# Expert gates as three bfloat16 parts instead of two scaled float16 parts

**Profiler page.** How to read it: one execution, slowest core, us unless ns; L and a number is a source line. 1 busy time by engine, 2 the same in 40 slices (tenths; PEclk the granted TensorE clock), 3 DMA queues, 4 the chain that set the end, 5 groups by cost and what they waited for, 6 DMA issues and landing times. The chain is left out here.

```text
span 1363.9 us, 25321 instructions
## 1 busy us (share of the span) xinstructions
PE 1322.4 (97%) x8825; PEld 1203.0 (88%) x8825; DVE 944.0 (69%) x1764; ACT 727.8 (53%) x1076; POOL 492.3 (36%) x276
## 2 busy tenths in 40 slices
PE   8999989999999999999999999999999999999997
PEld 7999889999999999998888888888788888999996
DVE  5778467999889557774666666666666667666665
ACT  5842465777777753334444444444454446444446
POOL 1001000878777866778878788100000000000000
PEclk8999999999999999999999999999999999999999
DMA  6349644666666665556777777766654225555552
GB/s 226 108 150 362 246 147 142 186 179 179 174 178 185 181 189 142 138 152 178 210 210 208 212 211 214 258 235 234 217 222 155 93 93 190 188 184 185 186 184 89
DMA packets 89805, 253.02 MB, mean 186 GB/s; under 512 B 41056, under 2 KB 57568, under 8 KB 62992
## 3 DMA queue, kind: packets, MB, share of 16 engines
q1 hardware_dynamic: 47712, 229.23, 48.0%
q0 software_dynamic: 42032, 22.99, 10.4%
HBM read 234.23 MB, written 17.96 MB: 185 GB/s over the span
## 5 line engine op out<-in xcount | busy, mean ns | idle before, releaser
L439 DVE TENSOR_TENSOR wlo<-raw,whi 128x1024 fp32r<-128x1024 f32 x412 | 502.8, 1223 | 178.8 <-ACT whi L426 163.5
L426 ACT ACTIVATE whi<-raw 128x1024 fp32r<-128x1024 f32 x412 | 434.7, 1058 | 329.3 <-PE ps L445 275.4
L404 POOL DMA_INDIRECT gates_dense<-gate,spot x256 | 480.7, 1878 | 198.9 <-issue 88.8
L443 PE MATMUL ps<-ahi,whi 128*128 128x256 f32 x1824 | 525.4, 288 | 8.1 <-DVE alo L520 4.5
L444 PE MATMUL ps<-alo,whi 128*128 128x256 f32 x1824 | 518.0, 284 | 0.0
L445 PE MATMUL ps<-ahi,wlo 128*128 128x256 f32 x1824 | 517.5, 284 | 0.0
L443 PEld LDWEIGHTS ps<-ahi,whi 128*128 128x128 f32 x1824 | 352.1, 193 | 14.3 <-issue 6.7
L444 PEld LDWEIGHTS ps<-alo,whi 128*128 128x128 f32 x1824 | 351.7, 193 | 0.9
L445 PEld LDWEIGHTS ps<-ahi,wlo 128*128 128x128 f32 x1824 | 351.6, 193 | 0.0
L443 PE MATMUL ps<-whi,phi 128*128 128x512 f32 x600 | 238.8, 398 | 4.6 <-DVE plo L1805 4.5
L445 PE MATMUL ps<-whi,plo 128*128 128x512 f32 x600 | 238.5, 397 | 0.0
(11 more groups left out here) (364 smaller groups left out, 1087.7 us busy)
## 6 DMA issues: line engine op xcount, KB each, us to landing
raw<-in_wts SPq DMA_DIRECT2D x205, 1024.0 KB
gates_dense<-pf POOLq DMA_DIRECT2D x4, 4096.0 KB, 30.0
gd<-gates_dense SPq DMA_DIRECT2D x22, 256.0 KB
gd<-gates_dense SPq DMA_DIRECT2D x10, 512.0 KB
gates_dense<-gate,spot POOLq DMA_INDIRECT x256
cst<-in_c POOLq DMA_DIRECT2D x1, 1216.0 KB, 6.2
xt<-in_x_tok SPq DMA_DIRECT2D x2, 512.0 KB, 4.6
raw<-in_wts SPq DMA_DIRECT2D x2, 512.0 KB, 8.3
```

Source lines behind the costliest of these rows:

```text
L404: pl.indirect_dma_start(out=dense, out_offset=bass.IndirectOffsetOnAxis(ap=spot[:, tb, h, k:k + 1], axis=0), in_=gate[:, tb, h, k:k + 1], ...
L426: nc.scalar.activation(whi[:, j, :], raw_tile(j // 2, j % 2), ACT.Copy).then_inc(s["w_hi"], 1)
L439: nc.vector.tensor_tensor(wlo[:, j, :], raw_tile(j // 2, j % 2), whi[:, j, :].bitcast(F32), ALU.subtract).then_inc(s["w_lo"], 1)
L443: nc.tensor.matmul(out_ap, wh, xh, start=first, stop=False, skip_group_check=True)
```

**Starting point.**

| what | us |
|---|---|
| median of 3 runs | 1380.73 (1365.71 to 1382.84) |
| the profiled execution | 1365.71 |
| its span in the trace | 1363.9 |
| PE busy | 1322.4 (97%) |
| PE weight loads busy | 1203.0 (88%) |
| VectorE (DVE) busy | 944.0 (69%) |
| ScalarE (ACT) busy | 727.8 (53%) |
| GpSimd (POOL) busy | 492.3 (36%) |

**Task.**

```python
def block(xb):                       # 128 tokens at a time, 8 heads
    ...
    top_s, top_pos = lax.top_k(cand, PEER_TOPK)
    idx = jnp.take_along_axis(cand_idx, top_pos, axis=-1)   # idx = key1 * 128 + key2
    gate = jax.nn.softmax(top_s, axis=-1)
    u = expert_down[idx]
    v = expert_up[idx]
    act = jax.nn.gelu(jnp.einsum("td,thkd->thk", xb, u).astype(jnp.float32), approximate=False)
    return jnp.einsum("thk,thkd->td", (gate * act).astype(v.dtype), v)
```

**Change tried.** Gates are split into three bfloat16 parts (a rounded copy, the rounded rest, and the rest of that) instead of two float16 parts of the gate times 2^15. The one-hots and the key operands become bfloat16 as well. The scale is gone from the split and from the multiply that applies the gates. Each token of a group has three accumulating matmuls instead of two.

```diff
-GATE_UP = 2.0 ** 15
...
-        kT = place("kT", [2, P], F16, at=aux)
-        gT = place("gT", [2, P], F16, at=aux)
-        iota = place("iota", [P, GT], F16, at=aux)
-        oh1 = place("oh1", [2, 2, SPLIT, GT], F16, at=aux)
+        kT = place("kT", [2, P], BF16, at=aux)
+        gT = place("gT", [3, P], BF16, at=aux)
+        grest = place("grest", [P], at=aux)
+        iota = place("iota", [P, GT], BF16, at=aux)
+        oh1 = place("oh1", [2, 3, SPLIT, GT], BF16, at=aux)
...
-        oh2 = place("oh2", [2, P, GT], F16, at=aux)
-        oheq = place("oheq", [2, SPLIT, GT], F16, at=aux)
+        oh2 = place("oh2", [2, P, GT], BF16, at=aux)
+        oheq = place("oheq", [2, SPLIT, GT], BF16, at=aux)
...
             def gate_group(j):
                 for t in range(GT):
-                    for part in range(2):
+                    for part in range(3):
                         m = tm(late(2 + j, SPLIT, base=t * SPLIT), oh2[:, j, :, t], oh1[:, j, part, :, t],
-                               start=part == 0, stop=part == 1)
+                               start=part == 0, stop=part == 2)
                 m.then_inc(s["g_ps"], 1)
...
-                    A(gT[:, 0, :], late(2, P, base=2 * P), ACT.Copy, scale=GATE_UP).then_inc(s["idxT_sb"], 1)
+                    A(gT[:, 0, :], late(2, P, base=2 * P), ACT.Copy).then_inc(s["idxT_sb"], 1)
...
-                V.tensor_tensor(oh1[:, j, :, :, :], oheq[:, j, :, :].unsqueeze(1).to_broadcast([P, 2, SPLIT, GT]),
-                                v.unsqueeze(2).to_broadcast([P, 2, SPLIT, GT]), ALU.mult).then_inc(s["oh1"], 1)
+                V.tensor_tensor(oh1[:, j, :, :, :], oheq[:, j, :, :].unsqueeze(1).to_broadcast([P, 3, SPLIT, GT]),
+                                v.unsqueeze(2).to_broadcast([P, 3, SPLIT, GT]), ALU.mult).then_inc(s["oh1"], 1)
...
-                V.scalar_tensor_tensor(v, v, 1.0 / GATE_UP, late(2 + n % 2, GT * SPLIT).rearrange("p (t e) -> p e t", t=GT),
-                                       ALU.mult, ALU.mult)\
+                V.tensor_tensor(v, v, late(2 + n % 2, GT * SPLIT).rearrange("p (t e) -> p e t", t=GT), ALU.mult)\
                  .then_inc(s["g_mul"], 1)
...
-            V.scalar_tensor_tensor(gT[:, 1, :], late(2, P, base=2 * P), GATE_UP, gT[:, 0, :], ALU.mult, ALU.subtract)
+            ch(V.tensor_tensor(grest[:, :], late(2, P, base=2 * P), gT[:, 0, :], ALU.subtract))
+            ch(V.tensor_copy(gT[:, 1, :], grest[:, :]))
+            ch(V.tensor_tensor(gT[:, 2, :], grest[:, :], gT[:, 1, :], ALU.subtract))
             V.tensor_copy(iota[:, :, :], b3(count[:, 0:P], GT)).then_inc(s["gate_parts"], 1)
```

More of the change, by code:

```diff
@@ L17 @@
 F32R = mybir.dt.float32r
-F16 = mybir.dt.float16
+BF16 = mybir.dt.bfloat16
 U32 = mybir.dt.uint32
@@ L108, in place @@
         def place(name, shape, dt=F32, at=None):
-            size = int(np.prod(shape)) * (2 if dt == F16 else 4)
+            size = int(np.prod(shape)) * (2 if dt == BF16 else 4)
             size = -(-size // 32) * 32
```

**Forecast.** TensorE was taken to bound the gated stage: four more matmuls a group at 71 ns, over 32 groups, add 9.1 us, with VectorE hidden. About 9 us on before's 1380.73 us gave 1389 us, range 1373 to 1396.

**After the run.** New time over old: 1.0058, so slower.

Over 20 runs each, the kernel after took 1375.32 us (median, 1372.98 to 1377.9) and the kernel before 1373.78 us (1360.33 to 1388.47). The ratio, taken over runs that lie within 1.5% of the fastest of their kernel, is 1.0058 with a 95% interval of 1.0038 to 1.0079: the change costs about 8 us, between 5 and 11. The plain medians differ by only 1.5 us, because half of the runs of before lie at 1379 us and above and none of after does. What sets the two kinds of runs apart is taken up with the last experiment.

What follows compares the result with a forecast made beforehand.

Steps and rivals of the forecast that it cites:

- What bounds the stage, and what the change costs: Gated stage: TensorE, busy 30.00 of 30.00 us, bounds it; four more matmuls a group over 32 groups add 9.1 us.
- The price of one matmul: Gate group on TensorE: eight matmul pairs hold the array 0.57 us, 71 ns each, so four more take 0.285 us.
- VectorE stays hidden: Gated stage: one-hot grows to about 0.72 us, VectorE's busy share to 2.97 us, under a turn of about 3.86.
- bfloat16 weights load faster: Rival, gate groups on TensorE: twelve matmuls at some 47 ns fit where eight did, time near 1381 us; no separate chance.
- VectorE loses its fast rate: Rival: three one-hot operations cost about a microsecond more a turn, end near 1415 us; slower by over 2% had 0.03.
- The absolute time: Whole kernel: 1389 us, range 1373 to 1396, from before's median of 1380.73 us; within 2% had 0.96.

Runs made afterwards that it cites:

- the last experiment: Kernels before and after, each without GpSimd's last 32 of 256 scatters: 1363.64 us (before) and 1374.07 us (after), ratio 1.0076.

**Why the prediction was right, and which of its terms was off.**

**What bounds the stage, and what the change costs: right.** The forecast was that TensorE bounds the gated stage and that four more matmuls a group add about 9 us, 0.7%. Measured were 0.58% (0.38 to 0.79), and a stretch from the first to the last matmul of the gate groups (the gated stage) that is longer by 10.9 us. The main cause is the third matmul per token: with only two of the three bfloat16 parts multiplied and all else as after, a turn of the loop (one group and one hidden tile) went back from 3.91 to 3.59 us, and with a third matmul added to the float16 kernel and nothing else, it went from 3.57 to 3.90.

**The price of one matmul: mis-sized.** The forecast took 71 ns, the group's 0.57 us from its first weight load to the next tile's, divided by eight. The four matmuls added to a group lengthened the turn by 0.34 us, 85 ns each, and with a fourth matmul per token four more cost 83 ns each. The timeline of TensorE's matmuls in before (start us, duration us) shows what the quotient missed:

```profile
550.00 0.82 PE L823 MATMUL ps<-oh,oh 128*128 128x88 f16 x8
550.62 0.37 PE L443 MATMUL ps<-ahi,whi 128*128 128x256 f32 x1
550.82 0.29 PE L444 MATMUL ps<-alo,whi 128*128 128x256 f32 x1
```

The next tile's first load, at 550.57 us, ran 0.05 us ahead of its matmul, and the tile's second matmul came 0.20 us behind the first, where tile matmuls are otherwise 0.12 apart. With these 0.13 us the group holds TensorE for 0.70 us, 88 ns a matmul. The distance between the group's matmuls would have been the better number as well: the eight took 0.82 us together and 0.262 each, so they start (0.82 - 0.262) / 7 = 80 ns apart. With it the sum is 10.2 us, and 10.9 us were measured in the stage.

**What the price is made of: not asked.** Each of these matmuls has a weight load of its own, and then the columns of its moving operand are streamed past the weights; the 88 columns lie four 16-bit elements apart here. Halving them to 44 brought the distance between weight loads from 76 to 40 ns, and 88 columns read contiguously had 39 ns. Half of the price thus goes with the step of the moving operand, though the contiguous kernel also read the same elements for all four tokens of a group, which no run parts from the step. The Trainium skill, "TensorE: Matmul & The Clock Gate", section "Back-to-back issue gap", gives about 81 ns for each matmul in a stream of weight load and matmul pairs with 128 moving columns, and says that both operations set the spacing. The 80 to 83 ns of 88 strided columns look like it, but 88 contiguous ones, each with a weight load of its own, were 39 ns apart by the loads and 41 by the matmuls, and the measurement decides for 88 columns; no run here moves 128. The Trainium skill, "SBUF — State Buffer", section "Door 1: The DMA port swizzle", holds that up to 8 bf16 elements can be strided over for free, as long as a 16-byte line is hit twice. This case's moving operand has a step of 4 such elements, two to a line, and cost 76 ns by the loads and 82 by the matmuls in place of 39 and 41, so the two differ here as well.

**VectorE stays hidden: right, to the hundredth.** Forecast were 0.72 us for the one-hot with three parts and 514 ns for the multiply; measured were 0.709 us and 514 ns, and VectorE still idled 23.5 us ahead of 29 of the subtractions that split a weight tile. By the Trainium skill, "VectorE: DVE Perf Modes", section "The perf-mode tier table (the rule you actually need)", a two-source operation on bfloat16 operands in SBUF runs at twice the base rate. The trace agrees, and for float16 too: 352 elements took 333 ns in float16 and 334 in bfloat16, and 704 more took 375 ns, 0.53 ns each, where the float32 subtraction of 1,024 elements took 1233 ns, 1.2 each.

**The rivals: both fell.** That bfloat16 weights load faster, so that nothing is lost, would have made twelve loads as short as eight; eight took 0.61 us in either type. That VectorE loses its fast rate needed a microsecond more a turn, and only 0.18 us for the larger one-hot came. The 1415 us given for it was also high by the rows that it stood on, unless VectorE's 0.7 us of waiting a turn stayed: 2.97 us busy and a microsecond more are 3.97 us against a turn of 3.57, which is 13 us over 32 turns.

**The absolute time: right in range, 14 us high at its middle.** 1389 us was forecast and 1375.32 measured. The middle was the 1380.73 us of three runs of before plus 9. Two of the three were of the long kind, which makes up half of before's 20 runs (1379 us and more) and none of after's. The long kind goes with GpSimd's 256 scatters: with 32 of them left out, ten runs of before lay at 1361.86 to 1369.01 us. What such a wait does to the loop was seen in the trace of the kernel with only 44 columns moved, where SyncE, which fetches the weights, waited 19.1 us for the scatter, TensorE idled for 17.1 and the mean granted clock of a 20 us slice fell to 0.71. That the long runs of before are such waits is inferred: GpSimd's 224th scatter started at 769.4 us in the trace of before, a short run, and at 786.8 in the trace without the last 32. Why no run of after is long stays open. SyncE came to that point at 870 us in its trace, 861 in before's, but GpSimd's last scatter started 7.5 us ahead of it in both, and one as late as at 44 columns (874.4 us) would have held up after as well. The cost of the third matmul is clearest where the scatter can't end last: with 32 scatters fewer in both kernels they took 1374.07 and 1363.64 us, 10.4 us apart. Against the short runs of before alone, whose median is 1364.7 us, after is 10.6 us longer. That the ratio of 0.58% came so close to the 0.7% forecast owes something to luck, as a price that was too low met a base with long runs in it.

**What to carry to other kernels.**

Price an added matmul in a stream by the distance between matmul starts of the same shape, not by a group's length over its count. Look at the stride of its moving operand before counting its columns: here a step of four 16-bit elements went with as much time as twice the columns. And when the runs of a kernel fall into two heaps some 15 us apart, look for a second chain that ends close to the first, here a scatter on GpSimd, before taking the median of three as the base: it hides gains (14 us shorter in the stage, and nothing of it at the end in seven runs of ten) and losses alike.

**What the runs showed that was not expected.**

- 88 moving 16-bit columns with a step of 8 bytes take 82 ns a matmul, contiguous ones 41 ns, at a granted clock of 1.00 in both; the weights had that step in both. The kernel after might have its three parts for less than the two of before cost: with contiguous columns the turn was 3.43 us, before's 3.57. Its gates belong to the wrong keys and tokens, though, and what it costs VectorE to lay the one-hots out that way was not measured.
- A weight load of 128 columns is listed with 111 to 138 ns, but such loads start 39 ns apart: the duration in the trace is not the price of one more load.
- A wait of 17 us on TensorE went with a mean granted clock of 0.86 and then 0.71 in the two 20 us slices around it.
- GpSimd's 224th scatter, behind the same work, started 17 us later in one execution than in another (786.8 and 769.4 us). With only 44 columns moved, three runs of ten ended 14 us under the kernel after and seven 4 us or more above it.
